# Norm sums, squares, casts and SiLU at other places in the engines' queues of a two-layer convolution and MLP trunk

## What was changed

The diff, cut to its core. The order function behind `tensor_engine` is changed in the same way as the queue. The squares and their sums are now counted by `SQUARES`, an order of their own, where they were counted by the order of the norms. In ScalarE's queue the SiLU of pair j-1 stands behind both taps of pair j, and not between them.

```diff
@@ -122,7 +122,7 @@
 
 def norm_at(i):
 
-    return (6, 4, 4, 4, 4, 4, 3)[i]
+    return 6 if i == 0 else 4
 
 
...
+    out = [("n1", 0, i) for i in range(NT)]
+    for l in range(L):
+        out += [("n2", l, 0), ("n2", l, 1)]
+        for i in range(NT):
+            if 1 <= i < NT - 1:
+                out.append(("n2", l, i + 1))
+            out.append(("n1", 1, i) if l == 0 else ("fin", 1, i))
+    return out
+
+
+SQUARES = {k: i for i, k in enumerate(square_order())}
+SQUARE_KEYS = list(SQUARES)
 SUMMED_PE = {k: i for i, k in enumerate([k for k in NORMS if k in PE_SUMMED])}
-SUMMED_POOL = {k: i for i, k in enumerate([k for k in NORMS if k not in PE_SUMMED])}
...
@@ -663,15 +679,16 @@
                 k = no % NSLOT
                 return ringg[:, k * UNIT:(k + 1) * UNIT]
 
-            def norm_sum(kind, l, i):
-                k = NORMS[(kind, l, i)]
-                b = bank("N", kind, l, i)
+            def norm_sum(kind, l, i, part=None):
+                k = SQUARES[(kind, l, i)]
+                b = BANK[("N", kind, l, i)] if part == 1 else bank("N", kind, l, i)
                 q.wait_ge(consts_set, 4)
                 if (kind, l, i) in SUMMED_PE:
-                    for c in range(NCH):
+                    for c in (range(NCH) if part is None else range(4 * part, 4 * part + 4)):
                         q.wait_ge(sq_made, 8 * k + c + 1)
                         mm(ps[:, b, :], lhsT=ones1024[:], rhs=sq[:, c % 4, :], start=c == 0, stop=c == 7).then_inc(sq_read, 1)
                     return
+                assert part is None
                 q.wait_ge(sqa_made, 7 * SUMMED_POOL[(kind, l, i)] + 7)
                 mm(ps[:, b, :], lhsT=ones1024[:], rhs=sqs[:, k % 2, :], start=True, stop=True).then_inc(n_done, 1)
...
@@ -698,6 +715,16 @@
                 else:
                     W = ring_unit("I", i, u)
                 W = W.rearrange("p (c n) -> p c n", c=NCH)
+                if u == 0 and (l, i) in ((0, 0), (1, 7)):
+
+                    bs = [bank("I", l, i, u, t) for t in range(2)]
+                    for c in range(NCH):
+                        q.wait_ge(h_made, 8 * NORMS[("n1", l, i)] + c + 1)
+                        for t in range(2):
+                            ins = mm(ps[:, bs[t], :], lhsT=W[:, c, t * 128:(t + 1) * 128], rhs=hI[i % 2][:, c, :], start=c == 0, stop=c == 7)
+                            if c == 7:
+                                ins.then_inc(in_done, 1)
+                    return
                 for t in range(2):
                     b = bank("I", l, i, u, t)
...
@@ -719,16 +746,18 @@
                                      rhs=conv[:, j * 32 + c, 2 - t:130 - t], start=t == 0, stop=t == 1)
                     ins.then_inc(cv_done, 1)
 
-            def out_proj(l, i, oc):
+            def out_proj(l, i, oc, part=None):
+
                 n = l * NT + i
                 W = ring_unit("O", l, i, oc // 2).rearrange("p (c n) -> p c n", c=NCH)
-                b = bank("O", l, i, oc)
+                b = BANK[("O", l, i, oc)] if part == 1 else bank("O", l, i, oc)
                 q.wait_ge(ys_in[n % 2], 16 * (n // 2 + 1))
-                for c in (4, 5, 6, 7, 0, 1, 2, 3):
+                for c in ((4, 5, 6, 7, 0, 1, 2, 3), (4, 5, 6, 7), (0, 1, 2, 3))[0 if part is None else part + 1]:
                     if c < 4:
                         q.wait_ge(ya_made, 4 * n + c + 1)
                     ins = mm(ps[:, b, :], lhsT=W[:, c, (oc % 2) * 128:(oc % 2 + 1) * 128], rhs=y_of(i)[:, c, :], start=c == 4, stop=c == 3)
-                ins.then_inc(o_done, 1)
+                if part != 0:
+                    ins.then_inc(o_done, 1)
 
             def up_pair(l, i, j):
...
@@ -781,19 +810,29 @@
                 ln_sum(l, 0)
                 for u in (5, 6, 7, 8):
                     in_unit(l, 7, u)
-                for oc in range(8):
+                for oc in range(3):
+                    out_proj(l, 0, oc, 0)
+                for oc in range(3):
+                    out_proj(l, 0, oc, 1)
+                for oc in range(3, 8):
                     out_proj(l, 0, oc)
                     if oc == 4:
                         ln_sum(l, 1)
+                    if oc == 6:
+                        norm_sum("n2", l, 0, 0)
                 in_unit(l, 7, 9)
-                norm_sum("n2", l, 0)
-                for oc in range(8):
+                norm_sum("n2", l, 0, 1)
+                for oc in range(4):
+                    out_proj(l, 1, oc, 0)
+                for oc in range(4):
+                    out_proj(l, 1, oc, 1)
+                for oc in range(4, 8):
                     out_proj(l, 1, oc)
                 for i in range(NT):
                     for j in range(NF):
                         up_pair(l, i, j)
                         if l == 0:
-                            if j == 0 and i >= 1:
+                            if j == 1 and i >= 1:
                                 norm_sum("n1", 1, i - 1)
                             if j in B_SLOTS and i >= 2:
                                 in_unit(1, i - 2, B_SLOTS[j])
@@ -802,14 +841,12 @@
                     if 1 <= i < NT - 1:
                         for oc in range(8):
                             out_proj(l, i + 1, oc)
-                            if oc == 3 and l == 1:
-                                norm_sum("fin", 1, i - 1)
-                    elif l == 1 and i == 7:
-                        norm_sum("fin", 1, i - 1)
                     for oc in range(8):
                         down(l, i, oc)
-                        if oc == 1 and i + 1 < NT:
+                        if oc == 0 and i + 1 < NT:
                             norm_sum("n2", l, i + 1)
+                        if oc == 3 and l == 1 and i >= 1:
+                            norm_sum("fin", 1, i - 1)
                         if oc == 2 and i + 2 < NT:
                             ln_sum(l, i + 2)
...
@@ -934,15 +971,15 @@
                 square("n1", 0, 0, c)
             root("n1", 0, 0)
             for i in range(NT - 1):
-                s0 = max(norm_at(i) - 4, 0)
+                s0 = norm_at(i) - 4
                 for u in range(10 if i < 6 else 8):
                     in_evict(0, i, u)
+                    if s0 <= u < s0 + 3:
+                        for c in range(3 * (u - s0), min(3 * (u - s0) + 3, 8)):
+                            square("n1", 0, i + 1, c)
                     if 1 <= u <= 4:
                         to_conv(0, i, u - 1)
-                    if s0 <= u < s0 + 4:
-                        square("n1", 0, i + 1, 2 * (u - s0))
-                        square("n1", 0, i + 1, 2 * (u - s0) + 1)
-                    if u == norm_at(i) + 1:
+                    if u == norm_at(i):
                         root("n1", 0, i + 1)
                     if i == 6 and u in (6, 7):
                         expand(0, u - 6)
@@ -978,11 +1015,11 @@
                     ln_silu(l, 0, j)
                 in_evict(l, 7, 8)
                 ln_squares(l, 1)
-                for c in range(5):
+                for c in range(4):
                     square("n2", l, 0, c)
                 ln_mu2(l, 1)
                 ln_root(l, 1)
-                for c in range(5, 8):
+                for c in range(4, 8):
                     square("n2", l, 0, c)
                 root("n2", l, 0)
...
@@ -993,12 +1030,12 @@
                     for j in range(NF):
                         tap(l, i, j, 0)
                         tail(l, i, j, 0)
+                        tap(l, i, j, 1)
+                        tail(l, i, j, 1)
                         if j > 0:
                             silu(l, i, j - 1)
-                        tap(l, i, j, 1)
-                        tail(l, i, j, 1)
                         if l == 0:
-                            if j == 1 and i >= 1:
+                            if j == 2 and i >= 1:
                                 root("n1", 1, i - 1)
                             if j in B_SLOTS and i >= 2:
                                 in_evict(1, i - 2, B_SLOTS[j])
@@ -1010,25 +1047,21 @@
                     if 1 <= i < NT - 1:
                         for c in range(NCH):
                             square("n2", l, i + 1, c)
-                            if l == 1 and c == 3:
-                                root("fin", 1, i - 1)
-                    elif l == 1 and i == 7:
-                        root("fin", 1, i - 1)
                     if i + 2 < NT:
                         ln_squares(l, i + 2)
+                    if i + 1 < NT:
+                        root("n2", l, i + 1)
                     dkind = "n1" if l == 0 else "fin"
                     for oc in range(8):
-                        if oc == 2 and i + 1 < NT:
-                            root("n2", l, i + 1)
-                        if oc == 4 and i + 2 < NT:
+                        if oc == 3 and i + 2 < NT:
                             ln_mu2(l, i + 2)
                             ln_root(l, i + 2)
-                        if oc == 7 and i + 2 < NT:
```

(120 more changed lines are left out.)

5 lines of the change are left out of this document (2 added, 3 removed).

## The program it belongs to

```python
def token_mixer(h, ...):                      # h (S, 1024)
    u = h @ w_in + b_in                       # 1024 -> 2560
    a_val, a_gate, g_b, g_c, v_sc = split(u)  # 512 each
    a = a_val * sigmoid(a_gate)
    a = causal_dwconv(a, conv_a_w) + conv_a_b # 31 taps
    a = silu(layernorm(a))
    s = g_b * causal_dwconv(g_c * v_sc, conv_b_w)  # 3 taps
    return concat([a, s]) @ w_out

def conv_ffn(h, ...):
    u = causal_dwconv(h @ w_up, conv_f_w)     # 1024 -> 5632, 3 taps
    gate, val = split(u)
    return (silu(gate) * val) @ w_down        # 2816 -> 1024

for l in range(2):
    x = x + token_mixer(rmsnorm(x, mix_norm_g[l]), ...)   # norm "n1"
    x = x + conv_ffn(rmsnorm(x, ffn_norm_g[l]), ...)      # norm "n2"
return rmsnorm(x, final_norm_g)                           # norm "fin"
```

## Where the time went without the edit

| what | value |
| --- | --- |
| median of 3 runs | 2947.42 us (2942.84 to 2948.47) |
| the profiled execution's own time | 2940.98 us |
| its span on the slowest core (core 2) | 2939.9 us |
| spans of all cores | 2924.2 to 2939.9 us |
| TensorE matmul busy | 2723.8 us (93%) |
| VectorE busy | 2124.9 us (72%) |
| ScalarE busy | 1370.2 us (47%) |
| GpSimd busy | 1064.2 us (36%) |
| mean granted TensorE clock, core 2 | 0.973 |
| TensorE's share of the chain that ended last | 47% |
| VectorE's share of that chain | 22% |

### Its profile

How to read it: one execution, slowest core, us unless ns; L and a number is a source line. 1 busy time by engine, 2 the same in 40 slices (tenths; PEclk the granted TensorE clock), 3 DMA queues, 4 the chain that set the end, 5 groups by cost and what they waited for, 6 DMA issues and landing times.

```text
span 2939.9 us, 44607 instructions; the slowest of 8 cores (2924.2 to 2939.9 us)
## 1 busy us (share of the span) xinstructions
PE 2723.8 (93%) x12433; PEld 1225.6 (42%) x12679; DVE 2124.9 (72%) x2742; ACT 1370.2 (47%) x2648; POOL 1064.2 (36%) x1233
## 2 busy tenths in 40 slices
PE   6888788999999999999999998899999999999997
PEld 2333343434444444444444444344444444444443
DVE  5566677776776858677785848787877878787765
ACT  3433454454463545446463536454354535444442
POOL 2212203444333343434333311244445454454431
PEclk9899898999999999999999999899999999999999
DMA  9977545676674947667584655345455454555453
GB/s 185 154 134 118 125 134 128 180 196 192 179 213 143 258 153 215 201 185 218 159 242 151 196 186 206 112 160 180 163 188 183 176 172 179 179 187 201 150 180 129
DMA packets 113583, 513.77 MB, mean 175 GB/s; under 512 B 13056, under 2 KB 13184, under 8 KB 106112
## 3 DMA queue, kind: packets, MB, share of 16 engines
q1 hardware_dynamic: 109872, 461.62, 46.9%
q0 software_dynamic: 3472, 49.29, 12.0%
HBM read 518.20 MB, written 85.98 MB: 206 GB/s over the span
## 4 chain that ended last, share of the span: by engine, by line
PE 47%; DVE 22%; issue 12%; ACT 9%; DMA 5%; POOL 4%; DVEq 1%; ACTq 0%; SPq 0%; POOLq 0%
PE ps L739 22%; PE ps L705 11%; PE ps L750 7%; PE ps L730 6%; DVE yacc L1175 4%; DVE yacc L1178 3%; ACT yacc L919 3%; DMA ringg<-sU 3%; DVE hup L1074 2%; DVE rstd L1059 2%; DVE hin L1074 1%; POOL lnt L1360 1%; DMA ringg<-wI 1%; DVE lnt L1164 1%; POOL yacc L1378 1%
## 5 line engine op out<-in xcount | busy, mean ns | idle before, releaser
L739 PE MATMUL ps<-hup,ringg 128*128 128x512 bf16 x5512 | 1235.6, 381 | 39.0 <-DVE yacc L1178 14.6
L739 PEld LDWEIGHTS ps<-hup,ringg 128*128 128x128 bf16 x5632 | 546.8, 98 | 715.3 <-issue 82.8
L705 PE MATMUL ps<-hin,ringg 128*128 128x512 bf16 x2514 | 602.2, 393 | 57.3 <-DVE hin L1074 43.5
L1387 POOL TENSOR_TENSOR ringg<-yacc 128x512 bf16<-128x512 f32 x352 | 448.2, 1273 | 526.0 <-ACT yacc L931 522.9
L1175 DVE SCALAR_TENSOR_TENSOR yacc<-ps,prm_sb,yacc 128x511 f32<-128x511 f32 x704 | 523.4, 743 | 144.9 <-ACT tails L924 136.8
L750 PE MATMUL ps<-ringg 128*128 128x512 bf16 x2755 | 612.4, 380 | 7.3 <-POOL ringg L1387 4.3
L1178 DVE SCALAR_TENSOR_TENSOR yacc<-ps,prm_sb,yacc 128x510 f32<-128x510 f32 x704 | 527.0, 749 | 74.7 <-DVE yacc L1175 1.8
L919 ACT ACTIVATE yacc<-ps,prm_sb 128x512 f32<-128x512 f32 x704 | 471.0, 680 | 133.7 <-PE ps L739 122.2
L931 ACT ACTIVATE yacc<-yacc 128x512 f32<-128x512 f32 x352 | 221.8, 630 | 457.1 <-POOL yacc L1378 453.2
L705 PEld LDWEIGHTS ps<-hin,ringg 128*128 128x128 bf16 x2560 | 255.6, 100 | 388.5 <-issue 113.1
L750 PEld LDWEIGHTS ps<-ringg 128*128 128x128 bf16 x2816 | 275.9, 98 | 337.5 <-issue 7.2
(11 more groups left out here) (88 smaller groups left out, 1818.2 us busy)
## 6 DMA issues: line engine op xcount, KB each, us to landing
ringg<-sU SPq DMA_DIRECT2D x352, 512.0 KB, 4.2
ringg<-sD SPq DMA_DIRECT2D x176, 512.0 KB, 3.5
ringg<-sI SPq DMA_DIRECT2D x80, 512.0 KB, 5.4
ringg<-sO SPq DMA_DIRECT2D x64, 512.0 KB, 4.3
sU<-wU POOLq DMA_DIRECT2D x22, 1024.0 KB, 13.6
xb<-x SPq DMA_DIRECT2D x8, 2048.0 KB, 17.2
xa<-x SPq DMA_DIRECT2D x7, 2048.0 KB, 19.0
sD<-wD POOLq DMA_DIRECT2D x10, 1024.0 KB, 12.0
```

What stands on the lines that cost most here:

```text
L705: ins = mm(ps[:, b, :], lhsT=W[:, c, t * 128:(t + 1) * 128], rhs=hI[i % 2][:, c, :], start=c == 0, stop=c == 7)
L739: ins = mm(ps[:, b, :], lhsT=W[:, c, t * 128:(t + 1) * 128], rhs=hU[:, c, :], start=c == 0, stop=c == 7)
L1387: p.tensor_tensor(out=g_t[:, j, :], in0=acc[k % 3][:, 0, :], in1=acc[k % 3][:, 1, :], op=ALU.mult).then_inc(g_made, 1)
```

## Forecast, written ahead of the run

With TensorE busy 93% of the span, its waits were taken to set the time. Terms of 28 + 12 + 10 + 15 + 8 + 4 + 3 + 5 = 85 us, less 20, gave 65 us off: 2882 us, range 2850 to 2920.

## Timing with the edit

The kernel now needs 3.2% less time.

| | before | changed |
| --- | --- | --- |
| runs compared | 2942.84 to 2958.54 us | 2848.76 and 2862.34 us |
| ratio of these runs | 1 | 0.9682, 95% interval 0.9622 to 0.9742 |
| spans of the cores, profiled execution | 2924.2 to 2939.9 us | 2824.5 to 2861.3 us |
| TensorE matmul busy, slowest core | 2723.8 us | 2693.8 us |
| granted TensorE clock, slowest core | 0.973 | 0.980 |

The change makes the kernel 3.2% faster, some 94 us.

What follows compares the result with a forecast made beforehand.

Steps and rivals of the forecast that it cites:

- Input stage of layer 0: Layer 0's input projection, the largest term: TensorE waits 35.1 us for the normalised input and 14.2 us for GpSimd's sums.
- earlier chunks: Input projection, layer 0: last two of eight chunks two units earlier, reciprocals one earlier; 28 of 35 us gone.
- earlier squares: Input projection, layer 0: squares start three a unit and end a unit earlier; 12 of 14 us gone.
- the clock: Input projection, layer 0: TensorE's clock was 0.90 in these stretches; closing the gaps gives 10 us.
- The two stretches of 50 us: Profile rows of the input stage, layer 0, from which the forecast read TensorE's clock of 0.90.
- casts that are done earlier: Weight casts finished earlier may remove one 5 us wait.
- n1 sum behind the second pair: Feed-forward, layer 0: sum moves behind a second pair of matmul groups; 15 of 18.2 us waiting for GpSimd's sums gone.
- Out-projection halves and split n2 sum: Tiles 0 and 1 begin with the half needing no layer norm, 8 of 18.3 us; n2 sum halved, 4 of 19.5.
- SiLU behind both taps: Second tap starts without waiting for GpSimd's head; TensorE waits only 14.6 us for taps, so 3 us gained.
- Loss for denser VectorE work: Denser reciprocals and chunks, banks free later, layer 1's final norm in the down projection, tile 6's store delayed: 20 us back.
- The delay of the last store: End of layer 1: the final norm delays the store of tile 6; part of the 20 us taken back.

## Afterwards

### Why the prediction was right in its time and wrong in its sum

The main cause of the faster kernel is the order of work in the engines' queues, in three shares of like size, found by undoing one at a time. With the sums, roots, reciprocals and chunks around the feed-forward's down-projection put back where they were, the stretches they act on took 31 us more: 20 in tiles 1 to 6 of layer 1 and 12 in layer 0's feed-forward. With SiLU put back between ScalarE's two taps they took 25 us more: 22 in layer 0's feed-forward and 3 in the last tile. With the out-projections of the first two tiles whole again, their stretches took 20.6 us more. By the kernel's time the first two are 23 and 18 us (ratio 0.9761 and 0.9744 to the kernel before, where the full change has 0.9682); the 95% intervals of both overlap with that of the full change, so the stretches carry the argument. With 8 us for the first up-projection tile, 6 for the place of the n1 sum and 2 for the input stage this is 93 of the 99 us by which the stretches shortened; the kernel's time fell by 94.

The forecast took 65 us off the time before. Its terms went as follows.

- **Input stage of layer 0, 50 us for earlier chunks (28), earlier squares (12) and the clock (10): this step failed.** It gained 2 us (360.7 to 358.5, median of the cores). The change also casts weights four times a tile and not three, and TensorE then stalled three times on the slowest core, 32.5 us, behind a late store and late loads of x. With three casts a tile put back in the changed kernel this stage took 315.0 us, and the kernel 40 us less (ratio 0.9546). There the three terms can be read against the kernel before, as means of the cores: TensorE's waits for the chunks fell from 40 to 23 us (17, not 28), those for GpSimd's sums from 14 to 4 us (10, not 12), and its busy time from 288.5 to 270.8 us at a granted clock of 0.95 and not 0.92 (18, not 10). So their sum came to 45 us, near the 50, with two terms too large and one too small, and the term left out, the load of the fourth cast, took nearly all of it. The two stretches of 50 us it rested on had a DMA share of 0.88 and 0.63; it took the clock from them and counted the earlier casts only as a gain of 5 us, never as a load on the transfers.
- **First up-projection tile, 5 us for casts that are done earlier: right in mechanism.** It took 76.0 and not 84.1 us; with three casts a tile put back it took 80.4 us, so about half of the gain hangs on the fourth cast, against the 40 us by which the kernel is slower for it.
- **n1 sum behind the second pair, 15 us: wrong in its cause.** The wait of 3 us a tile went, but put back behind the first pair the sum cost TensorE 2.1 us of waiting and the rest of layer 0 about 6 us in all (cores of one kernel lie up to 28 us apart there), and the kernel's ratio was 0.9692 against 0.9682. By the timelines the sum had been late because the last square stood behind the layer norm's SiLUs on ScalarE; in the changed kernel, where those stand earlier, it came 3.2 us into the tile and not 6.4.
- **Out-projection halves and split n2 sum, 8 + 4 = 12 us: right in mechanism, too small.** They hold 20.6 us. The forecast counted idle time alone; in layer 0, from the first out-projection to the first up-projection, the clock rose from 0.79 to 0.96 as well and gave 4.8 of 12.1 us.
- **SiLU behind both taps, 3 us: mis-sized.** It holds 18 us in the changed kernel by its time (25 by the stretches) and brought 16.5 us alone. The forecast took the 14.6 us of TensorE's waits for the taps as a ceiling, which it was not. Late taps also push what stands behind them on VectorE: with SiLU back between the taps, the input units woven into layer 0's feed-forward waited 13.5 us for their chunks. With SiLU alone moved in the kernel before, the wait for the taps in tiles 1 to 6 of layer 1 stayed at 12.1 us (12.0 before), while 6.4 us of waits for VectorE's additions to x went.
- **Loss for denser VectorE work, 20 us: not seen where it was feared.** The new places around the down-projection, which the forecast counted as a burden, hold 31 us of their stretches and 23 us of the kernel's time. The first tap of a layer 1 tile comes 3.0 us into the tile and not 7.0 us, and the stop of up to 2.5 us at the third pair goes. The delay of the last store did not show: from the last tile's up-projection to the last matmul it took 118.4 and not 121.4 us.

By the stretches the forecast had 48 us too much for the input stage, and too little for the rest: 9 us at the out-projections, 3 at the first up-projection tile, about 50 in the feed-forward tiles (67 us measured, 15 + 3 forecast), and the 20 us taken back, which no stretch lost. That the forecast of 2882 us stands near the measured 2855 us is luck: a missed loss of 48 us stood against some 80 us of gain that the terms did not have.

Three things stay open. That the SiLU edit holds 21.6 us in the rest of layer 0 in the changed kernel and brought 3.7 us there alone fits a gain hidden before behind the wait for the n1 sums, which stayed at 18.3 us with SiLU alone; no run separates the two. Which of the new places around the down-projection holds the 31 us was not taken apart; the timelines point at the layer norm's SiLUs ahead of a tile's first tap. And in two tiles the first input unit now takes its matmuls chunk by chunk, which the forecast left out and no run undoes alone. That the shares nearly add up does not make them independent: in tiles 1 to 6 of layer 1 SiLU brought 10 us alone and returned 0.5 us when undone.

### What to carry to other kernels

Look in each in-order queue for an instruction that waits on a long path (a transfer, or a hand-over through two other engines) and stands ahead of work that frees the matmul's banks; moving it behind can be worth far more than the matmul's own listed wait. Before transfers are moved into a stage, read the DMA share of that stage: here it was 0.63 to 0.88 with three casts a tile, and a fourth cost 40 us. Undo the parts of a bundled change one by one: here one part cost 40 us of what the rest had won, and another held about 6.

### What the runs showed of the hardware

- Casts at four a tile and not three (24.25 against 21.11 MB on the casting queue between 60 and 350 us) went with a 512 KB store issued by SyncE that landed in 17.9 and not 3.3 us, and 2 MB loads in 60.2 and not 11.2 us (buffer xa) and 25.5 and not 10.7 us (xb). With three a tile put back in the changed kernel the store landed in 10.6 us.
- A gap costs more than its length: in the changed kernel the 50 us with the stalls of 11.4 and 8.96 us ran at a mean granted clock of 0.72, where the stretches before and behind had 0.97 and 1.00. It was 0.50 (1.2 GHz) from 150 to 160 and from 185 to 195 us, during and behind the stalls, and 1.00 (2.4 GHz) from 165 to 180 us: 8 matmuls behind the second stall took 3.57 us, where 64 took 14.19 us at the full clock.
- A table load on ScalarE took 1.28 us, and the ACTIVATE behind it began 0.01 us later. The Trainium skill, "ScalarE: Activation LUTs", section "What ACT_TABLE_LOAD costs", measures about 1283 ns for the load, which the trace matches, and a drain of about 1380 ns besides, 2.66 us in all. That total does not show here: in the changed kernel a square ended at 1050.49 us, the load began at 1050.51 and the next ACTIVATE at 1051.80, so the switch took 1.31 us.
